# The experts' gather turned round: pick matrix stationary, token rows moving, then copied and transposed

## What was changed

The gather of one expert was 32 matmuls, each with a 128x128 block of the token rows stationary and 128 columns of the pick matrix moving. It becomes 8 matmuls with the pick matrix stationary and 512 columns of token rows moving, which leave the gathered rows unturned in the same two banks. ScalarE and VectorE copy one bank each, 128x512 float32, to a new SBUF tile `xg` (it shares its place with `ye_hi`), and TensorE turns it by eight 128x128 transposes, two steps of the loop later. In the loop the rows are gathered in step 7, copied in step 8 and turned in step 9. For the first expert the three stand directly one after the other, and VectorE's copy stands ahead of the low part of the first chunk's second half.

```diff
+        xg = nc.alloc_sbuf_tensor_at("xg_rows", [P, D], F32, offset=starts["W"] + 4 * 12288)
...
             # ScalarE
+            def take_rows(e):
+                act.wait_ge(rows_pe, e + 1)
+                copy(xg[:, 0:HALF], ps[6][:, :]).then_inc(rows_a, 1)
...
                     if up or q == NC:
                         moe_hT_step(e, q - 1)
+                    if q == NC - 3 and not last:
+                        take_rows(e + 1)
                     if q == NC - 1 and not last:
                         take_xg(e + 1)
...
+                take_rows(first)
                 take_xg(first)
...
             # VectorE
+            def take_rows(e):
+                dve.wait_ge(rows_pe, e + 1)
+                copy(xg[:, HALF:D], ps[7][:, :]).then_inc(rows_v, 1)
...
                         moe_hTl_step(e, q - 1)
+                    if q == NC - 3 and not last:
+                        take_rows(e + 1)
...
+                take_rows(first)
                 lo_up(0, moe_up_hi[HI_BUF[1]], 1, made + 2)
                 take_xg(first)
...
             # TensorE
-            def gather(e):
+            def pick_rows(e):
                 pe.wait_ge(pick_made, 2 * e + 2)
-                for k in range(KD):
+                for half in range(2):
                     for tt in range(TT):
                         for src in (xh, xl):
-                            last = mm(ps[6 + k // 4][:, (k % 4) * P:(k % 4 + 1) * P],
-                                      src[:, tt, k * P:(k + 1) * P], pick[:, tt, :],
+                            last = mm(ps[6 + half][:, :], pick[:, tt, :], src[:, tt, half * HALF:(half + 1) * HALF],
                                       start=(tt == 0 and src is xh), stop=(tt == TT - 1 and src is xl))
+                last.then_inc(rows_pe, 1)
+
+            def turn_rows(e):
+                pe.wait_ge(rows_a, e + 1)
+                pe.wait_ge(rows_v, e + 1)
+                for k in range(KD):
+                    last = nc.tensor.transpose(ps[6 + k // 4][:, (k % 4) * P:(k % 4 + 1) * P], xg[:, k * P:(k + 1) * P],
+                                               ident)
                 last.then_inc(gathered, 1)
...
                     if q == 7 and not last:
-                        gather(e + 1)
+                        pick_rows(e + 1)
+                    if q == 9 and not last:
+                        turn_rows(e + 1)
...
-                gather(first)
+                pick_rows(first)
+                turn_rows(first)
                 pe.wait_ge(xg_v, 2 * first + 2)
```

More of the change, by code:

```diff
@@ L315, in build @@
         pick_made, gathered, xg_a, xg_v = [sem(n) for n in ("pick_made", "gathered", "xg_a", "xg_v")]
+        rows_pe, rows_a, rows_v = sem("rows_pe"), sem("rows_a"), sem("rows_v")
         pickT_pe, pickT_a, ye_a, ye_v, scattered, y_added = [sem(n) for n in (
```

## The computation

```python
def moe_swiglu(x, router, w_gate, w_up, w_down):
    xt = x.reshape(-1, x.shape[-1])
    logits = (xt @ router).astype(f32)
    top_v, top_i = lax.top_k(logits, TOP_K)
    gates = jax.nn.softmax(top_v, axis=-1)
    combine = jnp.sum(jax.nn.one_hot(top_i, N_EXPERTS, dtype=f32) * gates[..., None], axis=1)
    y = jnp.zeros_like(xt)
    for e in range(N_EXPERTS):
        y = y + combine[:, e:e + 1].astype(xt.dtype) * swiglu(xt, w_gate[e], w_up[e], w_down[e])
    return y.reshape(x.shape)
```

## Where the time went without the edit

| | |
|---|---|
| median of 3 runs | 1361.49 us (1351.61 to 1362.48) |
| the profiled execution, its own time | 1358.55 us |
| its span | 1356.7 us |
| TensorE busy in the span | 1269.5 us (94%) |
| VectorE, ScalarE busy | 964.2 us (71%), 743.2 us (55%) |
| share of TensorE in the chain that ended last | 85% |
| granted TensorE clock, 522 to 532 us (the first gather) | 0.50 |
| granted TensorE clock, 560 to 1330 us (the experts) | 1.00 |
| ScalarE, two casts of 128x512 out of PSUM for `xg_hi` | 1.07 us |
| VectorE, one 128x2048 low part of a weight chunk | 2.29 us |
| TensorE's wait for `gu_lo` from VectorE, 560 to 1330 us | 9.3 us, 7 times |
| VectorE's wait for ScalarE's `moe_up_hi`, same stretch | 66.4 us, 70 times |
| ScalarE's wait for TensorE's transposes, same stretch | 196.0 us, 85 times |

### Profiler output for the unedited kernel

One profiled execution on the slowest core, in us unless ns is written; L12 is line 12 of the kernel. 1 busy time (PEld: TensorE's weight loads), 2 busy tenths in 40 slices (PEclk: granted clock), 3 DMA queues, 4 the chain that ended last, 5 costly groups with the idle time before them and its releaser, 6 DMA issues.

```text
span 1356.7 us, 16742 instructions
## 1 busy us (share of the span) xinstructions
PE 1269.5 (94%) x6052; PEld 1042.7 (77%) x6052; DVE 964.2 (71%) x1109; ACT 743.2 (55%) x845; POOL 18.1 (1%) x16
## 2 busy tenths in 40 slices
PE   6989989999979887999999999999999999999993
PEld 5978778888767746788788787788787787787782
DVE  4445664444336535878978978978988988988984
ACT  3243334444302504767767767767767667667771
POOL 0000000000001300000000000000000000000000
PEclk9965799999979895999999999999999999999997
DMA  9350044656350321698798788789789779779760
GB/s 360 127 217 1 32 169 193 239 237 240 141 217 24 132 94 50 259 404 323 307 391 336 306 379 347 311 362 361 310 349 376 308 336 390 310 327 395 311 279 33
DMA packets 43935, 348.78 MB, mean 257 GB/s; under 512 B 5264, under 2 KB 11760, under 8 KB 18416
## 3 DMA queue, kind: packets, MB, share of 16 engines
q1 hardware_dynamic: 38592, 334.93, 61.3%
q10 hardware_dynamic: 5296, 13.24, 2.7%
HBM read 347.08 MB, written 1.07 MB: 257 GB/s over the span
## 4 chain that ended last, share of the span: by engine, by line
PE 85%; DVE 8%; ACT 3%; issue 3%; DMA 0%; DVEq 0%; ACTq 0%
PE ps L1442 23%; PE ps L1444 22%; PE ps L1443 22%; PE ps L1423 6%; PE ps L1542 2%; PE ps L1792 2%; PE ps L1516 2%; DVE gu_lo L928 2%; PE ps L1528 1%; PE ps L1774 1%; ACT moe_up_hi L601 1%; DVE W L1351 1%; DVE dn_lo L928 1%; ACT W L643 1%; PE ps L1430 1%
## 5 line engine op out<-in xcount | busy, mean ns | idle before, releaser
L928 DVE TENSOR_TENSOR gu_lo<-gu,moe_up_hi 128x2048 fp32r<-128x2048 f32 x176 | 402.6, 2288 | 70.0 <-ACT moe_up_hi L601 69.1
L601 ACT CAST moe_up_hi<-gu 128x2048 fp32r<-128x2048 f32 x176 | 336.5, 1913 | 0.0
L1442 PE MATMUL ps<-moe_up_hi,xg_hi 128*128 128x512 f32 x704 | 279.6, 397 | 13.0 <-DVE gu_lo L928 10.9
L1444 PE MATMUL ps<-moe_up_hi,xg_lo 128*128 128x512 f32 x704 | 275.6, 391 | 0.0
L1443 PE MATMUL ps<-gu_lo,xg_hi 128*128 128x512 f32 x704 | 275.1, 391 | 0.0
L928 DVE TENSOR_TENSOR dn_lo<-dn,moe_dn_hi 128x2048 fp32r<-128x2048 f32 x88 | 201.1, 2285 | 12.0 <-ACT moe_dn_hi L601 12.0
L601 ACT CAST hT_hi<-ps 128x256 fp32r<-128x256 f32 x110 | 41.0, 372 | 289.4 <-PE ps L1774 199.5
L601 ACT CAST moe_dn_hi<-dn 128x2048 fp32r<-128x2048 f32 x88 | 168.7, 1917 | 19.3 <-PE ps L1444 19.0
L1443 PE MATMUL ps<-dn_lo,hT_hi 128*128 128x512 f32 x440 | 172.1, 391 | 0.0
L1442 PEld LDWEIGHTS ps<-moe_up_hi,xg_hi 128*128 128x128 f32 x704 | 132.6, 188 | 51.3 <-DVE gu_lo L928 21.7
L1444 PEld LDWEIGHTS ps<-moe_up_hi,xg_lo 128*128 128x128 f32 x704 | 132.6, 188 | 28.5
(11 more groups left out here) (232 smaller groups left out, 1663.1 us busy)
## 6 DMA issues: line engine op xcount, KB each, us to landing
gu<-in_l_exp_gate_up SPq DMA_DIRECT2D x88, 2048.0 KB, 11.9
dn<-in_l_exp_down SPq DMA_DIRECT2D x88, 1024.0 KB, 12.0
gu<-in_l_ffn_gate_up SPq DMA_DIRECT2D x11, 2048.0 KB, 9.3
dn<-in_l_ffn_down SPq DMA_DIRECT2D x11, 1024.0 KB, 4.7
W<-in_l_w_out ACTq DMA_DIRECT2D x2, 4096.0 KB, 17.7
W<-in_l_w_in SPq DMA_DIRECT2D x4, 1608.0 KB, 13.0
W<-in_l_w_cols SPq DMA_DIRECT2D x5, 1024.0 KB, 12.8
gu<-in_l_cmpk_w SPq DMA_DIRECT2D x1, 2048.0 KB, 18.1
```

Source lines behind the costliest of these rows:

```text
L601: return nc.scalar.copy(dst, src)
L928: return v.tensor_tensor(dst, src, hi.bitcast(F32), ALU.subtract)
L1442: mm(dst, a_hi, b_hi, start=start, stop=False)
L1444: return mm(dst, a_lo, b_hi, start=False, stop=stop)
```

## On the chip

Run time went down by 0.5%.

| | before | after |
|---|---|---|
| median of 12 runs | 1360.63 us (1351.61 to 1362.52) | 1351.73 us (1350.08 to 1356.64) |
| the profiled execution, its own time | 1358.55 us | 1350.64 us |
| its span | 1356.7 us | 1348.8 us |

The ratio is 0.995, with a 95% interval of 0.9934 to 0.9967: half a per cent of 1360.63 us is 6.8 us, and the interval goes from 4.5 to 9.0 us. The two medians lie further apart, 8.9 us, and the two profiled executions 7.9 us; before alone spreads over 11 us.

The account below looks back on a forecast made before the run. TensorE was taken to bound the kernel, busy 98.7 of 100 us. Gains of 5.6 us in seven loop gathers and 0.6 us at the first, about 6 us off 1361.5, gave 1356 us, range 1348 to 1362 us.

Parts of the forecast that it names:

- the sum of 5.6 and 0.6 us: Whole kernel: 0.8 us per expert, 5.6 us for seven, plus 0.6 us at the first gather; 6 us off 1361.5 us.
- The wide matmuls in the loop: Experts' loop: 3.52 us of narrow matmuls become 1.8 us of wide ones plus 0.9 us of transposes, gaining 0.8 us per expert.
- The copies: Experts' loop: copies of about 0.55 us each fall in VectorE's waits for ScalarE, a step early, so TensorE shouldn't wait.
- The experts' boundary: Between experts, where TensorE already waits 1.3 us for VectorE: much of the 5.6 us gain may be lost.
- The first gather: Exposed, ahead of the loop, at clock 0.50: 6.9 us becomes 6.3 us of matmuls, copy with handovers and transposes, gaining 0.6 us.
- VectorE's low part of a weight chunk: First gather: placed behind VectorE's copy, it runs beside the transposes and hardly sticks out.
- The strongest way to the other side: First gather's copy gap delays the clock's rise from 0.50, or late low parts stall TensorE; 1 us per expert gives 1364 us.

## Review

### Why the prediction was right

**The main cause.** The kernel is bounded by TensorE through the experts' loop, and the gather's time there fell: 32 matmuls of 128 columns took 3.52 us of it, and the eight of 512 columns and the eight transposes together take 2.7 us. From one expert to the next it was 100.68 us before and 99.76 us after, seven times 0.92 us, 6.4 of the 7.7 us that the profiled execution gained from the gather on. With the loop's gathers alone turned round the distance was 99.77 us and the kernel 7.0 us shorter from the same point; with the first gather alone it stayed at 100.69 us and the gain was 1.0 us. And where the eight transposes were issued twice, which adds 0.88 us of TensorE's time per expert and no work on another engine, the distance went back to 100.64 us; with those of the loop alone doubled it was 100.82 us.

**The sum and the forecast.** Forecast were 6 us and 1356 us, within 1%; measured were 6.8 us by the ratio (4.5 to 9.0) and a median of 1351.73 us, inside the range of 1348 to 1362 us. Against the 7.7 us that the trace shows from the gather on, the sum of 5.6 and 0.6 us is 1.5 us short: 0.8 us too little for the first gather and 0.8 too little for the loop, nothing for the 0.5 us that the clock took back, and 0.4 us behind the last matmul, where nothing was changed. That the ratio's 6.8 us lies nearer to the forecast is a matter of its wide interval and not of the sum. The median came 4.3 us below the forecast, since the two medians lie 8.9 us apart; how much of that is the spread of 11 us in the runs of before can't be told.

**The wide matmuls in the loop.** Forecast were 1.8 us for eight, where 32 narrow ones took 3.52 us, and 0.9 us for the transposes, a gain of 0.8. Measured were 0.23 us per wide matmul and 0.88 us for the transposes, a gain of 0.89 by TensorE's starts and 0.92 by the experts' distance. A matmul of 128 columns is far from a quarter of one of 512: it is one half, 0.11 against 0.23 us at full clock and 0.21 against 0.43 us in the first gather at half clock. So per column the narrow form costs twice as much, and the change halves the gather and pays a quarter of the old time for transposes. The Trainium skill, in "TensorE: Matmul & The Clock Gate", section "LDWEIGHTS (loading the stationary operand)", puts the ns of a weight load at its columns divided by 1.2, which makes an estimate of 107 ns for 128 columns; that agrees with the 0.11 us between narrow matmuls at full clock, each of which loads new weights, but not with their 0.21 us at half clock. That the load and not the short stream sets the narrow distance is what other matmuls of the kernel before point to, with a new stationary operand of 128 columns each and fewer columns moving; the first pair of rows is at full clock, the second at half:

```profile
465.04 1.90 PE L1542 MATMUL ps<-kvbuf,W 128*128 128x64 f32 x16
466.78 1.04 PE L1528 MATMUL ps<-cst,W 128*128 128x128 f32 x8
...
520.09 0.57 PE L1759 MATMUL ps<-route,W 128*128 128x8 f32 x2
520.52 0.57 PE L1760 MATMUL ps<-route,W 128*128 128x8 f32 x2
```

Sixteen of 64 columns take 1.74 us by starts, 0.11 us each, and two of 8 columns take 0.43 us, 0.21 us each: the same distances as with 128 columns. These operands are float32 and not the fp32r of the gather, and no run changed the columns of the gather alone.

**The copies.** The step was that they fall in idle time and that the transposes needn't wait for them. That held: no wait of TensorE for the copied rows shows in the loop, and the distance between experts fell by all of TensorE's saving. But the reason given, idle time in VectorE's waits for ScalarE, left out what the copy holds up. ScalarE's copy stands ahead of a cast that feeds VectorE and then TensorE, and there 0.28 us were to spare; with each copy issued twice the distance was 100.15 us. An engine that idles 30% of the time had almost no room at this place. And without the two steps between the matmuls and the transposes the change gains nothing: with the copies and transposes directly behind, TensorE waited 1.06 us per expert, the distance was 101.07 us and the kernel was at 1.0022 of before.

**The experts' boundary.** It was feared that much of the gain would be lost where TensorE already waits 1.3 us for VectorE at each expert. Nothing was: the wait is 9.3 us in seven before and 9.4 us after. The traces point to why, though no run took it apart: there ScalarE itself first waits 3.0 us for TensorE's last down matmul before it casts `ye_hi`, and VectorE waits for that cast, so the delay hangs on TensorE's own progress and moves along with it.

**The first gather.** Forecast was a gain of 0.6 us, measured 1.37 us, from 9.06 to 7.69. The mis-sized term is the transposes: 1.9 us were put down for half clock, they took 1.07 us, because the clock had risen by then (1.00 granted from 526 to 528 us). The matmuls, 3.4 us, were right, and so was the copy with its handovers, from the place of a next matmul, 525.33 + 0.23 = 525.56, to the transposes at 526.59, 1.0 us. VectorE's low part of a weight chunk, put behind its copy, was to run beside the transposes and hardly stick out; it runs from 526.36 to 528.64, the low part of the gathered rows, which the up matmuls need, starts only then, at 528.56, and TensorE's wait for that grew from 2.00 to 2.24 us.

**The clock.** The strongest way to the other side was that the pause for the copy in the first gather would put off the rise of the clock. Half of that came, and not through the copy: the clock was at full for the transposes behind it and fell in the next pause, of 2.24 us for the casts (granted 1.00 from 526 to 528 us, 0.68 to 530, 0.50 to 535). So the last rise came 5.5 us behind the first up matmul (535.4) where it had come 4.5 us behind it (536.0). The timelines of TensorE show it as the place where a matmul's duration drops from 0.63 to 0.39 us; before, and then after:

```profile
535.48 0.63 PE L1442 MATMUL ps<-moe_up_hi,xg_hi 128*128 128x512 f32 x1
535.91 0.44 PE L1443 MATMUL ps<-gu_lo,xg_hi 128*128 128x512 f32 x1
536.19 0.39 PE L1444 MATMUL ps<-moe_up_hi,xg_lo 128*128 128x512 f32 x1
```

```profile
534.76 0.63 PE L1461 MATMUL ps<-moe_up_hi,xg_lo 128*128 128x512 f32 x1
535.18 0.57 PE L1459 MATMUL ps<-moe_up_hi,xg_hi 128*128 128x512 f32 x1
535.59 0.39 PE L1460 MATMUL ps<-gu_lo,xg_hi 128*128 128x512 f32 x1
```

One microsecond more at half clock costs 0.5 us, and that is what the stretch behind the first gather gave back: from the first up matmul to the next expert's first pick matmul it is 66.30 us before and 66.79 us after. Against the 1.37 us that leaves 0.9 us for the first gather as a whole, by the account; with the first gather alone changed it was 1.0 us.

### What to carry to other kernels

Cost matmuls by the measured distance of their starts and not by their columns: here, each with a new stationary operand, one with 128 columns moving cost half of one with 512, so making the short operand the stationary one halved the gather and won even after eight transposes were paid for. Put a round trip through other engines' copies a step or two of the loop apart, for the same instructions placed back to back cost more than they won. And judge the room for an added instruction by the place where it is put, by when what comes behind it is needed, not by the engine's idle share.

### What the hardware showed that was not expected

In eight profiled executions, one of each kernel, the clock rose inside or right behind the first gather in all six where that was of wide matmuls (512 columns), and in neither of the two where it was of narrow ones (128 columns). In the kernel before and in the one with the loop alone changed, 32 narrow matmuls over 6.9 us all ran at half clock. In the six kernels with eight wide ones, over about 3.5 us, the transposes behind them ran at full clock: 1.06 to 1.07 us for eight in five of them, 1.94 us for sixteen in the sixth, where eight at half clock took 1.97 us in the front. Then, after TensorE had stood for the casts, the up matmuls began at half clock again in five of the six, for 5.2 to 6.0 us, and at full clock in the one that had sixteen transposes there, whose granted clock stayed at 1.00 from 528 to 534 us, over the pause of 2.0 us. What tells this one from the others was not tested further; it is one profiled execution.

The Trainium skill says in "TensorE: Matmul & The Clock Gate", section "Part 4: PE-mode transpose", that a transpose of 128x128 takes about 275 ns in one kernel and that the full clock does not engage for transposes. The traces agree with the first, 0.27 us for one of float32 in the experts' loop before, and differ on the second: behind matmuls at full clock the transposes start 0.11 us apart, and at half clock 0.21 us. Whether transposes alone would raise the clock no run here shows.
